# An 8-slot ring of 2 MB transfers laid under the projection's buffers, and a routing with fewer operations, in a float32 layer with attention, retention and 32 experts

**Profiler page.** One profiled execution on the slowest core, in us unless ns is written; L12 is line 12 of the kernel. 1 busy time (PEld: TensorE's weight loads), 2 busy tenths in 40 slices (PEclk: granted clock), 3 DMA queues, 4 the chain that ended last, 5 costly groups with the idle time before them and its releaser, 6 DMA issues.

```text
span 1417.3 us, 15181 instructions
## 1 busy us (share of the span) xinstructions
PE 1058.2 (75%) x5978; PEld 587.0 (41%) x5978; DVE 385.4 (27%) x549; ACT 277.7 (20%) x433; POOL 62.4 (4%) x46
## 2 busy tenths in 40 slices
PE   7999999999996766667576556757756664765656
PEld 6988878888885413113113111312312221231211
DVE  4448976555654012012011001201201010110111
ACT  5445455446442001001000000100100000010000
POOL 1000251400100000000000000000000000000000
PEclk9999999999998888798688888878888788887868
DMA  8744644545656699999999999999999999999997
GB/s 271 237 144 163 207 141 158 178 150 175 217 178 268 266 421 422 422 422 421 421 422 422 422 422 422 422 422 422 422 422 423 422 422 422 422 421 421 421 422 295
DMA packets 97193, 481.54 MB, mean 340 GB/s; under 512 B 7768, under 2 KB 12016, under 8 KB 48384
## 3 DMA queue, kind: packets, MB, share of 16 engines
q1 hardware_dynamic: 96544, 478.91, 84.6%
q0 software_dynamic: 608, 2.07, 0.5%
HBM read 478.85 MB, written 2.10 MB: 339 GB/s over the span
## 4 chain that ended last, share of the span: by engine, by line
DMA 48%; PE 44%; SPq 3%; DVE 2%; issue 2%; ACT 1%; DVEq 0%; ACTq 0%
DMA ring<-w_dram 47%; PE ps L1412 10%; PE ps L1173 8%; PE ps L1175 8%; PE ps L1174 8%; SPq L330 3%; PE ps L1437 2%; PE ps L1374 1%; PE ps L1394 1%; DVE w_lo L734 1%; PE ps L1189 1%; DMA xs<-x_dram 1%; PE ps L1479 1%; PE ps L1205 0%; PE ps L1133 0%
## 5 line engine op out<-in xcount | busy, mean ns | idle before, releaser
L1412 PE MATMUL ps<-ring,flat 128*32 128x512 f32 x2048 | 329.5, 802 | 229.9 <-DMA ring<-w_dram 228.9
L1412 PEld LDWEIGHTS ps<-ring,flat 128*32 128x32 f32 x2048 | 88.9, 141 | 469.6 <-issue 469.6
L1173 PE MATMUL ps<-w_hi,zT_hi 128*128 128x512 f32 (+2 forms) x576 | 221.8, 385 | 1.7 <-DVE w_lo L734 1.7
L1437 PE MATMUL ps<-ring,flat 128*32 128x512 f32 x992 | 150.7, 762 | 92.7 <-DMA ring<-w_dram 92.1
L1174 PE MATMUL ps<-w_lo,zT_hi 128*128 128x512 f32 (+2 forms) x576 | 218.6, 380 | 0.0
L1175 PE MATMUL ps<-w_hi,zT_lo 128*128 128x512 f32 (+2 forms) x576 | 218.6, 379 | 0.0
L734 DVE TENSOR_TENSOR w_lo<-ring,w_hi 128x1024 fp32r<-128x1024 f32 (+2 forms) x144 | 180.8, 1275 | 137.5 <-ACT w_hi L463 136.8
L1099 DVE TENSOR_TENSOR xs<-xs,ps 128x512 f32<-128x512 f32 x64 | 44.0, 687 | 523.5 <-PE ps L1394 523.4
L463 ACT CAST w_hi<-ring 128x1024 fp32r<-128x1024 f32 (+2 forms) x144 | 143.2, 1015 | 104.7 <-PE ps L1175 98.3
L668 ACT ACTIVATE flat<-ps 128x512 f32<-128x512 f32 x8 | 4.8, 597 | 605.0 <-PE ps L1412 605.0
L1437 PEld LDWEIGHTS ps<-ring,flat 128*32 128x32 f32 x992 | 39.5, 135 | 197.4 <-issue 194.8
(11 more groups left out here) (187 smaller groups left out, 476.5 us busy)
## 6 DMA issues: line engine op xcount, KB each, us to landing
ring<-w_dram SPq DMA_DIRECT2D x380, 1024.0 KB, 19.0
ring<-w_in_dram SPq DMA_DIRECT2D x48, 1024.0 KB, 5.0
ring<-w_out_dram SPq DMA_DIRECT2D x16, 1024.0 KB, 5.1
ring<-w_in_dram SPq DMA_DIRECT2D x4, 608.0 KB, 8.3
ring<-w_in_dram SPq DMA_DIRECT2D x4, 576.0 KB, 3.8
xs<-x_dram SPq DMA_DIRECT2D x4, 512.0 KB, 9.1
ring<-w_dram SPq DMA_DIRECT2D x4, 512.0 KB, 11.6
ring<-w_dram SPq DMA_DIRECT2D x8, 256.0 KB, 12.0
```

The lines of the kernel that those rows point to most:

```text
L1173: mm(b, zh[:, c, t], wh, start=(c == 0), stop=False)
L1412: last = mm(ps[part, up, :], h_e[:, c, part], w[m][:, cc * NB:(cc + 1) * NB], start=(c == 0), stop=(c == C - 1))
L1437: last = mm(ps[part, 4 + n, :], hm_T[:, j, part], w[m][:, n * NB:(n + 1) * NB], start=(j == 0), stop=(j == J - 1))
```

**Starting point.**

| | before |
|---|---|
| time, median of 3 runs | 1419.45 us (1419.27 to 1419.57) |
| the profiled execution's own time | 1419.5 us |
| its span in the profile | 1417.3 us |
| mean granted TensorE clock, share of full speed | 0.873 |
| PE busy | 1058.2 us (75%) |
| VectorE (DVE) busy | 385.4 us (27%) |
| ScalarE (ACT) busy | 277.7 us (20%) |
| DMA packets and bytes | 97193, 481.54 MB, mean 340 GB/s |
| chain that ended last | DMA 48%, PE 44% |

**Reference program.**

```python
def rms_norm(x, g):
    y = xf * lax.rsqrt(jnp.mean(xf * xf, axis=-1, keepdims=True) + EPS)
    return (y * g.astype(jnp.float32)).astype(x.dtype)
...
def hier_moe(h, w_group, w_router, w1, w3, w2):
    g_logits = h32 @ w_group.astype(jnp.float32)
    g_prob = jax.nn.softmax(g_logits, axis=-1)
    g_sel = jnp.argmax(g_logits, axis=-1)
    g_gate = jnp.take_along_axis(g_prob, g_sel[:, None], axis=-1)
    e_logits = jnp.einsum('nd,gde->nge', h32, w_router.astype(jnp.float32))
    e_logits = jnp.take_along_axis(e_logits, g_sel[:, None, None], axis=1)[:, 0]
    top_v, top_i = lax.top_k(e_logits, TOP_EXPERTS)
    top_w = jax.nn.softmax(top_v, axis=-1) * g_gate
    expert_id = g_sel[:, None] * EXPERTS_PER_GROUP + top_i
    comb = jnp.sum(jax.nn.one_hot(expert_id, N_EXPERTS, dtype=jnp.float32) * top_w[..., None], axis=1)
    a = jnp.einsum('nd,edf->nef', hf, w1)
    b = jnp.einsum('nd,edf->nef', hf, w3)
    y = jnp.einsum('nef,efd->nd', jax.nn.silu(a) * b * comb[..., None].astype(h.dtype), w2)
...
def reference(...):
        h = rms_norm(x, norm1_g[l])
        proj = h @ w_in[l]
        ...
        attn_out = dsa_attention(aq, ak, av, iq, ik, iw)
        ...
        mixed = jnp.concatenate([attn_out.astype(x.dtype), ret_out], axis=-1) @ w_out[l]
        x = x + mixed
        x = x + hier_moe(rms_norm(x, norm2_g[l]), w_group[l], w_router[l], w1[l], w3[l], w2[l])
```

**Patch.** The ring gets eight slots of 2 MB (16.8 MB) and lies under `flat`, the raw loads and the split activations. A chunk is 2 MB with 16 KB in each partition; a team has 24 chunks, a group is four of them (8.4 MB) as before. The first three chunks are issued between the last loads of w_out, the next four as the projection's buffers come free, the eighth after the second top-8 of the routing. The gain of the second norm goes from the activations into the router's weights and into the copy behind each gather; ScalarE scales the activations by the norm's reciprocal root; the routing has fewer operations, and two rank matmuls come before the first pick. The first team gathers half its columns, uses the first chunks, then gathers the rest. SiLU is one ScalarE table function in place of an exponential and three VectorE operations. The last group (8.4 MB) comes in pieces of 4, 2 and 2 times 512 columns for each expert.

The core of the diff:

```diff
+EARLY = UNITS // 2 - 7
...
-RING = 12
-UP_CHUNKS, DOWN_CHUNKS = 8 * TEAM, 4 * TEAM
+RING = 8
+RING_ORDER = [0, 1, 2, 4, 5, 6, 7, 3]
+UP_CHUNKS, DOWN_CHUNKS = 4 * TEAM, 2 * TEAM
 TEAM_CHUNKS = UP_CHUNKS + DOWN_CHUNKS
 LAST_GROUP = TEAM_CHUNKS - TEAM
-LAST_PIECES = [(0, 2), (2, 1), (3, 1)]
+LAST_PIECES = [(0, 0, 4), (1, 0, 2), (1, 2, 2)]
+STORES = [(0, 2), (2, 1), (3, 1)]
...
 def chunk_slot(k):
 
-    return (k + 8) % RING
+    return RING_ORDER[k % RING]
...
-        ring = sb("ring", [P, RING, 2048])
...
+        ring = sb("ring", [P, RING, 4096])
+
+        def under_ring(name, at, n, dt=F32, parts=P):
+            return nc.alloc_sbuf_tensor_at(name, [parts, n], dt, offset=base + 4 * at)
+
+        FLAT = TH * IN_WIDTH
+        flat = under_ring("flat", 0, FLAT)
+        raw_buf = under_ring("raw_buf", 4 * 4096, RAW * 2048)
+        zT_hi = under_ring("zT_hi", 6 * 4096, 4096, F32R)
+        zT_lo = under_ring("zT_lo", 7 * 4096, 4096, F32R)
+        gates_buf = under_ring("gates_buf", FLAT, 1224)
...
+            def load(k, number):
+
+                m = k % TEAM
+                expert = bass.ds(number * TEAM + m, 1)
+                if k < UP_CHUNKS:
+                    q, up = k // (2 * TEAM), k // TEAM % 2
+                    src = (w3_v if up else w1_v)[expert, q]
+                else:
+                    q = (k - UP_CHUNKS) // TEAM
+                    src = w2_v[expert, :, q * 4096:(q + 1) * 4096]
+                sp.dma_start(ring[:, chunk_slot(k), :], src.rearrange("o p n -> (o p) n")).then_inc(landed[chunk_slot(k)], 16)
...
+                if q == EARLY:
+                    sp.wait_ge(bank_full, rt_turned)
+                if EARLY <= q < EARLY + 3:
+                    load(q - EARLY, 0)
...
-            for k in range(RING):
-                if k < RAW:
-                    sp.wait_ge(lo_done, UNITS - 2 * (RAW - 1 - k))
-                elif k == RAW:
-                    sp.wait_ge(unit_used, UNITS)
-                load(k, chunk(k, 0))
+            sp.wait_ge(lo_done, UNITS - 4)
+            load(3, 0)
+            sp.wait_ge(lo_done, UNITS)
+            load(4, 0)
+            sp.wait_ge(unit_used, UNITS)
+            load(5, 0)
+            load(6, 0)
+            sp.wait_ge(e_max, 1)
+            load(7, 0)
             for k in range(RING, TEAM_CHUNKS):
                 sp.wait_ge(ring_used, k - RING + 1)
-                load(k, chunk(k, 0))
+                load(k, 0)
...
+            act.wait_ge(rstd_ready, 3)
+            for j in range(4):
+                for th in range(TH):
+                    cols = slice(j // 2 * 1024, (j // 2 + 1) * 1024)
+                    nc.scalar.activation(z[:, th, j * NB:(j + 1) * NB].rearrange("p (c q) -> p c q", c=4),
+                                         xs[:, th, cols].rearrange("p (q c) -> p c q", c=8)[:, j % 2 * 4:j % 2 * 4 + 4, :], ACT.Copy,
+                                         scale=st[:, RSTD2 + th:RSTD2 + th + 1]).then_inc(z_done, 1)
...
-                    nc.scalar.copy(h_e[:, 4 * j:4 * j + 4, :].rearrange("p c s -> p (c s)"),
-                                   ps[:, 2 + j % 2, :]).then_inc(h_e_ready, 1)
-
+                    for cc in range(4):
+                        c = 4 * j + cc
+                        last = nc.scalar.activation(h_e[:, c, :], ps[:, 2 + j % 2, cc * P:(cc + 1) * P], ACT.Copy,
+                                                    scale=g2_col[:, c:c + 1])
+                    last.then_inc(h_e_ready, 1)
+
+            act.wait_ge(g2_in, 32)
...
-                nc.scalar.activation(e_sb, ps[:, 0, :], ACT.Exp, scale=-1.0).then_inc(e_done, 1)
+                nc.scalar.activation(e_sb, ps[:, 0, :], ACT.Silu).then_inc(silu_done, 1)
...
-            def gain_x2(nb, th):
-                v.wait_ge(x2_done, 2 * nb + th + 1)
-                if nb == 0:
-                    v.wait_ge(g2_in, 16)
-                cols = slice(nb * NB, (nb + 1) * NB)
-                V.tensor_tensor(z[:, th, cols].rearrange("p (c q) -> p c q", c=4),
-                                xs[:, th, cols].rearrange("p (q c) -> p c q", c=4),
-                                g2_row[:, cols].rearrange("p (q c) -> p c q", c=4), ALU.mult).then_inc(z_done, 1)
...
+            def top(a, src):
+                n = [mark(V.max(top8[:, th, a, :], src[:, th, :])) for th in range(TH)]
+                for th in range(TH):
+                    v.wait_ge(dve_order, n[th])
+                    last = mark(V.max_index(idx8[:, th, a, :], top8[:, th, a, :], src[:, th, :]))
+                V.tensor_scalar(small[:, :, 2 * a:2 * a + 1], top8[:, :, a, 0:1], -1.0, None,
+                                ALU.mult).then_inc((g_max, e_max)[a], 1)
+                v.wait_ge(dve_order, last)
+                ordered(V.tensor_copy(idxf[:, :, a, :], idx8[:, :, a, :]))
+
+            top(0, g_pad)
             for th in range(TH):
+                n = mark(V.tensor_scalar(em[:, th, :], gid, idxf[:, th, 0, 0:1], OFF, ALU.not_equal, ALU.mult))
+            v.wait_ge(dve_order, n)
+            ordered(V.tensor_tensor(em, em, logit[:, :, GROUPS:36], ALU.add))
+            top(1, em)
+            ordered(V.tensor_tensor(oh, iota32.unsqueeze(1).unsqueeze(1).broadcast_to([P, TH, 2, EXPERTS]),
+                                    idxf[:, :, 1, 0:2].unsqueeze(3).broadcast_to([P, TH, 2, EXPERTS]), ALU.is_equal))
+            V.tensor_tensor(sel, oh[:, :, 0, :], oh[:, :, 1, :], ALU.add).then_inc(sel_ready, 1)
+            v.wait_ge(sel_ready, 1)
+            v.wait_ge(ranks_done, 1)
+            ordered(V.scalar_tensor_tensor(posm, ps[:, 1, 0:2 * EXPERTS].rearrange("p (t e) -> p t e", t=TH), 1.0, sel,
+                                           ALU.add, ALU.mult))
...
+            def pick_tokens(g):
...
+                V.tensor_tensor(pick_p, col, it, ALU.is_equal).then_inc(pick_ready, 1)
+
+            pick_tokens(0)
...
+            mm(ps[:, 1, 0:2 * EXPERTS], before, sel.rearrange("p t e -> p (t e)"), start=True, stop=False)
+            mm(ps[:, 1, EXPERTS:2 * EXPERTS], ones, sel[:, 0, :], start=False, stop=True).then_inc(ranks_done, 1)
+            mm(ps[:, 4, 64:96], ones, sel[:, 0, :], start=True, stop=False)
+            mm(ps[:, 4, 64:96], ones, sel[:, 1, :], start=False, stop=True).then_inc(totals_done, 1)
...
+            def up(it, q):
+
+                pe.wait_ge(h_e_ready, it * 4 + (2 * q + 2))
+                for up in range(2):
+                    w = [landed_now(it, (2 * q + up) * TEAM + m) for m in range(TEAM)]
+                    for cc in range(8):
+                        c = 8 * q + cc
+                        for m in range(TEAM):
+                            part = slice(SLOTS * m, SLOTS * (m + 1))
+                            last = mm(ps[part, up, :], h_e[:, c, part], w[m][:, cc * NB:(cc + 1) * NB],
+                                      start=(c == 0), stop=(c == C - 1))
+                    last.then_inc(ring_used, TEAM)
+
+            def ups(it):
+                up(it, 0)
+                scatter(it)
+                up(it, 1)
...
+            def first_team():
+
+                pe.wait_ge(pick_ready, 1)
+                for j in range(2):
+                    pe.wait_ge(z_done, 2 * j + 2)
+                    gather(0, j)
+                up(0, 0)
+                for j in (2, 3):
+                    pe.wait_ge(h_e_ready, j - 1)
+                    pe.wait_ge(z_done, 2 * j + 2)
+                    gather(0, j)
+                up(0, 1)
+                between(0)
+
             def team(it):
+                ups(it)
+                pe.wait_ge(added, it * 8 + 16)
+                between(it)
+
+            def between(it):
+                pe.wait_ge(pick_ready, it + 2)
+                for j in range(4):
+                    pe.wait_ge(h_e_ready, it * 4 + (j + 3))
+                    gather(it + 1, j)
...
+                down(it, range(2))
```

More of the change, by code:

```diff
@@ new lines, in build @@
+        em = route[:, 0:64].rearrange("p (t e) -> p t e", t=TH)
+        oh = route[:, 64:192].rearrange("p (t a e) -> p t a e", t=TH, a=2)
+        top8 = route[:, 192:224].rearrange("p (t a n) -> p t a n", t=TH, a=2)
+        idxf = route[:, 224:256].rearrange("p (t a n) -> p t a n", t=TH, a=2)
+        small = route[:, 256:272].rearrange("p (t n) -> p t n", t=TH)
+        comb = route[:, 272:336].rearrange("p (t e) -> p t e", t=TH)
+        sel = route[:, 336:400].rearrange("p (t e) -> p t e", t=TH)
@@ new lines, in build @@
+        posm = route[:, 400:464].rearrange("p (t e) -> p t e", t=TH)
+        g_pad = route[:, 464:480].rearrange("p (t n) -> p t n", t=TH)
+        g_exp = route[:, 480:488].rearrange("p (t n) -> p t n", t=TH)
+        h_e = side_buf[:, 0:2048].rearrange("p (c s) -> p c s", c=C)
+        y_sb = side_buf[:, 2048:4096]
+        pick_p = side_buf[:, 4096:4352].rearrange("p (t e s) -> p t e s", t=TH, e=TEAM)
+        gate_p = side_buf[:, 4352:4608].rearrange("p (t e s) -> p t e s", t=TH, e=TEAM)
+        gate_T = side_buf[:, 4608:4864]
@@ L263, in build @@
```

(161 more changed lines are left out.)

215 lines of the change are left out of this document (86 added, 129 removed).

**Outcome.** New time over old: 0.9768, so faster.

| | before | after |
|---|---|---|
| time, median | 1419.43 us (1419.27 to 1419.57, 4 runs) | 1386.65 us (1385.75 to 1387.02, 4 runs) |
| span in the profile | 1417.3 us | 1385.0 us |
| mean granted TensorE clock | 0.873 | 0.859 |
| PE busy | 1058.2 us | 979.6 us |
| DMA packets | 97193, 481.54 MB | 69468, 480.57 MB |

The ratio is 0.9768, with a 95% interval of 0.9751 to 0.9785: 32.8 us faster.

The account below looks back on a forecast made before the run. The experts' weight stream was taken to bound the kernel from about 476 us on. From 1419.5 us, minus 9.9 (ring), 8.5 (restart), 4 (rate) and 2 (tail) gave 1395; predicted 1395.5 us, range 1385 to 1405.

Parts of the forecast that it names:

- the sum: Whole kernel: 1419.5 - 9.9 - 8.5 - 4 - 2 = 1395 us, the forecast's terms taken together.
- the tail: After the last weight byte: pieces of the last 8 MB group arrive earlier relative to their matmuls, minus 2 us.
- the shorter routing: From the logits to the gather: 12.9 us shrinks to an estimated 6, with fewer small operations.
- The rate: Experts' weight stream: 16 KB rows have half as many packets, 422 to 425 GB/s, 3 to 6 us over 386 MB.
- The capacity: Ring before the first group is used: 16.8 MB instead of 12.6, 4.2 MB more, worth 9.9 us.
- The earlier restart: Weight stream after its gap: the first slots come free some 8.5 us earlier.
- The gain multiply taken out: Ahead of the transposes, before the gather: a multiply of 2.02 us goes.
- Gathering only half first: First team, before its first chunks are used: half the gather is enough, minus 4.5 us.
- the first group: First matmuls after the gather: the group is twice as large, plus 3.7 to 5 us.
- The groups of 8.4 MB do not starve the DMA: Later groups: 8 MB take 20 us to land, PE needs 7.3 to 12.5 plus a gather; two groups keep DMA fed.
- The strongest way to a slower kernel: DMA starved 4 us at each of seven gathers, early loads delay w_out units: 1423 us; slower given 0.04.

**Why the prediction was right on the direction, and where its sizes failed.**

The kernel took 1386.65 us where 1395.5 was forecast in a range of 1385 to 1405. It became 32.8 us faster; the sum had 24.

**The main cause** is that the stream of the experts' weights, which bounds the kernel from about 470 us on, is faster, has fewer bytes left and starts again sooner: 13.9, 9.9 and 7.7 of the 32.3 us by which the spans differ, worked out from the two traces, and 0.8 us for the tail. With rows of 8 KB put back alone the kernel took 13.2 us more, with 4.2 MB less in the ring 10.5 us more, and with the whole gather first 3.1 us more. The rest of the earlier restart, above all the shorter routing, was not taken back alone; its share is argued from the traces.

**The rate was the most mis-sized term.** The forecast allowed 422 to 425 GB/s for rows of 16 KB in place of 8 KB and called it 3 to 6 us (422 to 425 GB/s over 386 MB are 0 to 6.5 us); the sum took 4. It is 428.2 against 421.7 GB/s, 13.9 us, the largest single term. With 8 KB rows put back into the changed kernel, as 1 MB transfers, it took 1399.8 us and ran at 421.6 GB/s. With 8 KB rows in 2 MB transfers it took 1399.9 us at 421.8 GB/s, with half as many of the small packets under 512 B, of which each transfer leaves one on each DMA engine (2249 instead of 4505 in 700 us). So the rows alone make 13.2 us, and the number of transfers makes none. Each of the 16 DMA engines moves 16 KB in 612 ns at 428.2 GB/s and in 622 ns at 421.7: one packet saved is worth about 9.5 ns.

The trace of the kernel before could have sized this, as its last 4 MB come in rows of 4 and then 2 KB, with the DMA as full as before. The stretches of these rows (1392 to 1395 and 1398 to 1401 us), and one of 8 KB rows before them:

```profile
1384.00:1390.00 6.00, 3.64 (x32) 1.13 (x32) 0.00 (x0) 0.00 (x0) 0.00 (x0) 1.00 1.01 422
1392.00:1395.00 3.00, 0.80 (x4) 0.23 (x8) 0.00 (x0) 0.00 (x0) 0.00 (x0) 0.61 1.01 406
1398.00:1401.00 3.00, 3.00 (x24) 0.87 (x20) 0.00 (x0) 0.00 (x0) 0.00 (x0) 0.75 1.05 386
```

The last column is GB/s. Between 8 and 4 KB one packet saved is worth 12.0 ns of an engine, between 4 and 2 KB 8.4 ns. Taken over to 16 KB rows, that is an estimate of 427.5 to 430 GB/s. The stretches are short and their transfers smaller too, so this is an estimate and no proof; the proof is the two runs with 8 KB rows.

The Trainium skill, on its page "DMA: Bandwidth & Descriptors", section "Why small descriptors are slow (HBM only)", names a fixed cost of about 3 cycles for each packet and 32 bytes of descriptors for each operation. Worked out from its figures, at 32 bytes a cycle, that is an estimate of 128 bytes' time for each packet saved, 0.8% of 16 KB; the two traces show 1.5%, and the measurement decides.

**The capacity was right in size, wrong in its reason.** The forecast put 9.9 us on 4.2 MB more in the ring, "since three 2 MB loads run under the output projection". With the last two of the first eight chunks held back until the first group was used, the kernel took 1397.2 us, 10.5 more: the size holds. But with the three early loads taken out it took 1386.6 us, no difference: the DMA filled all 16.8 MB by about 461 us anyway, ahead of the restart at 468 to 470. What counts is how much the ring can hold until its first slots come free, not that the filling starts early.

**The earlier restart** was forecast as 8.5 us and is 7.7 by the DMA's rows, with terms that missed on both sides and partly cancelled. The gain multiply taken out and the shorter routing were put at 8.9 us; the gather starts 9.0 us earlier (452.07 instead of 461.04 us). Gathering only half first was put at 4.5 us and gave 3.1: the half took 5.86 us and not half of 8.93, at a granted clock of 0.64 where the whole gather before had 0.82. The forecast took the first group, of 8.4 MB instead of 4.2, to need 3.7 to 5 us more; it needed 3.3 (7.0 instead of 3.67). The wait for ScalarE between the gather and the first group, which the forecast left out, grew by 1.2 us, from 0.98 to 2.15: scaling the activations on ScalarE takes 9.06 us, and the copies behind the gather come after it. That makes 7.6 us for the moment at which the first group is given back. With the whole gather put first again the kernel took 1389.8 us, 3.1 more, so the half gather is worth some 3 us.

**The groups of 8.4 MB do not starve the DMA**, as forecast: its share is 1.01 from 900 to 1350 us, and PE waits for the DMA between the groups while the DMA engines never run dry. The strongest way to a slower kernel, stalls at each gather and a held-up output projection, did not come: the DMA was full at 407 GB/s from 380 to 400 us with PE busy all the 20 us, and the last matmuls of the output projection start at 441.2 us before and 440.9 us after the change.

**The tail** was put at 2 us less and is about 0.8 less, by what is left of the spans; this was not tested alone.

**What to carry to other kernels.**

In a stream that keeps all DMA engines full, ask for the cost of one packet as well as for that of one transfer: here the rows' size decided and the transfers' number did not. Count a ring's worth by the bytes that it holds at the moment when its first slot is given back; loads issued earlier than needed to fill it by then bring nothing. If a transfer has to be split, split it by columns and not by partitions: two halves of the columns cost 13 us here, two halves of the partitions 867 us. Look also at the end of a stream, where it often comes in smaller pieces: its rate beside that of the long stretch gives the cost of a packet before anything is changed.

**What the runs showed of the hardware that was not expected.**

- A transfer over 64 partitions runs at half the rate, also when its twin for the other 64 is queued right behind it. With each chunk split so, the changed kernel took 2253.5 us and streamed at 218 GB/s instead of 428, while the DMA share still read 1.01: the share shows that packets are under way, not that they move at full rate. The Trainium skill, page "SBUF — State Buffer", section "Door 1: The DMA port swizzle (why `[64,N]` ≈ `[32,N]`)", says that partitions 0 to 63 reach only 8 of the 16 ports and puts them at about 218 GB/s; the run agrees. Its section "Can I just issue two DMAs to hit both halves?" answers no, and the run agrees with that too.
- 8 KB rows stream at 421.6 to 421.8 GB/s and 16 KB rows at 428.2, in transfers of 1 or 2 MB alike for the former. In the tail of the kernel before, rows of 4 KB ran at 406 GB/s and rows of 2 KB at 386, at a DMA share of 1.01 and 1.05.
- PE spent 979.6 us busy instead of 1058.2 on the same experts' products; the mean record of the matmuls with w1 and w3 fell from 802 to 712 ns, with a mean granted clock that did not rise (0.859 against 0.873). From 600 to 1300 us such a record takes 589 ns at least and 1063 ns at most in both kernels, and the median fell from 718 to 592 ns: more of them are near the short end. It was off the path here, and why was not tested.
